# Weight pairs as four blocks of 512 KB, loaded with four 4 KB runs per partition

### Which function is being tuned?

```python
def _layer(x, c, w_ada, b_ada, w_in, w_pool_grp, pool_scale, sinks, w_pool_up, w_attn_up, w_out, ln_g, ln_b):
    mod = jax.nn.silu(c) @ w_ada + b_ada                 # w_ada 2048 x 6144
    shift, scale, gate = jnp.split(mod, 3, axis=-1)
    u = x * (1 + scale[:, None, :]) + shift[:, None, :]  # x 1 x 1024 x 2048
    h = u @ w_in                                         # w_in 2048 x 8704
    p_in, p_gate, q, k, v, a_gate, g_merge = jnp.split(h, [...], axis=-1)
    y_pool = _pool_mixer(p_in, w_pool_grp, pool_scale) * jax.nn.silu(p_gate)
    y_attn = _sliding_window_attention(q, k, v, sinks) * jax.nn.silu(a_gate)
    g_pool, g_attn = jnp.split(jax.nn.sigmoid(g_merge), N_BRANCHES, axis=-1)
    merged = g_pool * (y_pool @ w_pool_up) + g_attn * (y_attn @ w_attn_up)
    out = merged @ w_out
    return _layernorm(DEEPNORM_ALPHA * x + gate[:, None, :] * out, ln_g, ln_b)
```

### Which lines change?

The tiles that are loaded singly stay in a tensor of the old form, now shorter (`w_single`, still with PAD). The 66 pairs move to a tensor `w_pairs` of shape [66, 4, 128, 1024]: each pair is 2 MB in one piece, made of four blocks of 512 KB, and each block holds 4 KB for every partition. The load of a pair has the same destination as before, and reads four runs of 4 KB for each partition, 512 KB apart. The number of loads, their sizes, their order and their waits stay.

```diff
+SEGS = 4
+SEG = 2 * TILE // SEGS
...
-def hybrid_layer(nc, xt, cols_in, ln_in, w_rows, w_grp, out):
+def hybrid_layer(nc, xt, cols_in, ln_in, w_pairs, w_rows, w_grp, out):
...
-        w_stream = w_rows[:, 0:len(STREAM) * TILE].rearrange("p (n t) -> p n t", t=TILE)
+        w_single = w_rows[:, 0:(len(STREAM) - PAIRED + HEAD) * TILE].rearrange("p (n t) -> p n t", t=TILE)
...
                     if n % 2 == 0:
                         slot_free(n)
                         slot_free(n + 1)
-                        sp.dma_start(raw[:, n % RAW:n % RAW + 2], w_stream[:, n:n + 2]
+                        pair = raw[:, n % RAW:n % RAW + 2].rearrange("p n t -> p (n t)")
+                        sp.dma_start(pair.rearrange("p (s t) -> p s t", s=SEGS),
+                                     w_pairs[(n - HEAD) // 2].rearrange("s p t -> p s t")
                                      ).then_inc(pair_landed[n // 2 % PAIRS], 16)
...
-                    sp.dma_start(raw[:, n % RAW], w_stream[:, n]).then_inc(landed[alone(n) % RAW], 16)
+                    sp.dma_start(raw[:, n % RAW], w_single[:, alone(n)]).then_inc(landed[alone(n) % RAW], 16)
...
-    w_stream = np.zeros((P, len(STREAM) * TILE + PAD), np.float32)
-    for m, (kind, n) in enumerate(STREAM):
-        w_stream[:, m * TILE:(m + 1) * TILE] = w_mod[n] if kind == "mod" else by_stage[WEIGHTS[n][0]](*WEIGHTS[n][1:])
+    tiles = [w_mod[n] if kind == "mod" else by_stage[WEIGHTS[n][0]](*WEIGHTS[n][1:]) for kind, n in STREAM]
+    single = np.stack(tiles[:HEAD] + tiles[PAIRED:], 1).reshape(P, -1)
+    w_single = flat(np.concatenate([single, np.zeros((P, PAD))], axis=1))
+    pairs = np.stack(tiles[HEAD:PAIRED]).reshape(-1, 2, P, TILE).transpose(0, 2, 1, 3)
+    w_pairs = flat(pairs.reshape(-1, P, SEGS, SEG).transpose(0, 2, 1, 3))
```

More of the change, by code:

```diff
@@ L366, in _ @@
                 if tile == ("w", NW - 1):
-                    sp.dma_start(raw[:, n % RAW, 0:FRONT], w_stream[:, n, 0:FRONT]).then_inc(landed[alone(n) % RAW], 16)
+                    sp.dma_start(raw[:, n % RAW, 0:FRONT], w_single[:, alone(n), 0:FRONT]).then_inc(landed[alone(n) % RAW], 16)
                 elif tile == ("mod", 3 * NK - 1):
                     for i in range(LAST_PARTS):
-                        sp.dma_start(raw[:, n % RAW, part_cols(i)], w_stream[:, n, part_cols(i)]
+                        sp.dma_start(raw[:, n % RAW, part_cols(i)], w_single[:, alone(n), part_cols(i)]
                                      ).then_inc(part_landed[i], 16)
@@ L373, in _ @@
                     for h in range(2):
-                        sp.dma_start(raw[:, w % RAW, half_cols(h)], w_stream[:, w, half_cols(h)]
+                        sp.dma_start(raw[:, w % RAW, half_cols(h)], w_single[:, alone(w), half_cols(h)]
                                      ).then_inc(half_landed[h], 16)
                 else:
-                    sp.dma_start(raw[:, n % RAW], w_stream[:, n]).then_inc(landed[alone(n) % RAW], 16)
+                    sp.dma_start(raw[:, n % RAW], w_single[:, alone(n)]).then_inc(landed[alone(n) % RAW], 16)
             def store(n):
@@ L1197 @@
     ln_in = flat(np.concatenate([np.repeat(ln_mid, 3, axis=0), row_consts], axis=1))
-    shared = {"ln_in": ln_in, "w_stream": w_stream, "w_grp": w_g}
+    shared = {"ln_in": ln_in, "w_pairs": w_pairs, "w_single": w_single, "w_grp": w_g}
     x = np.asarray(x)[0]
@@ L1210 @@
     tensors = {name: nc.dram_tensor(name, a.shape, F32, kind="ExternalInput").ap() for name, a in per_core[0].items()}
-    names = ("xt", "cols", "ln_in", "w_stream", "w_grp")
+    names = ("xt", "cols", "ln_in", "w_pairs", "w_single", "w_grp")
     out = nc.dram_tensor("out", [D // NB, T, NB], F32, kind="ExternalOutput").ap()
```

### Where does the old version spend its time?

How to read it: one execution, slowest core, us unless ns; L and a number is a source line. 1 busy time by engine, 2 the same in 40 slices (tenths; PEclk the granted TensorE clock), 3 DMA queues, 4 the chain that set the end, 5 groups by cost and what they waited for, 6 DMA issues and landing times.

```text
span 481.3 us, 4277 instructions; the slowest of 8 cores (478.7 to 481.3 us)
## 1 busy us (share of the span) xinstructions
PE 416.6 (87%) x1651; PEld 270.9 (56%) x1651; DVE 328.3 (68%) x322; ACT 186.4 (39%) x198; POOL 5.3 (1%) x26
## 2 busy tenths in 40 slices
PE   2884897697789869999899898987999999999994
PEld 2832332242233323677576687865778777777682
DVE  0455266526626460497998988688877789998876
ACT  1500020000000002665657655445667766666402
POOL 4000000000000000000000000000000000000000
PEclk9997887788778786889999989998999999999998
DMA  7999999999999999999999999999999999999982
GB/s 221 331 343 350 345 347 342 342 350 345 346 343 338 339 346 347 339 313 340 345 345 345 349 346 346 343 346 349 349 343 346 340 331 345 346 344 338 336 296 88
DMA packets 13423, 159.80 MB, mean 332 GB/s; under 512 B 1494, under 2 KB 1622, under 8 KB 2780
## 3 DMA queue, kind: packets, MB, share of 16 engines
q1 hardware_dynamic: 12816, 157.03, 95.2%
q10 hardware_dynamic: 588, 2.51, 1.5%
HBM read 158.49 MB, written 1.05 MB: 331 GB/s over the span
## 4 chain that ended last, share of the span: by engine, by line
DMA 46%; PE 32%; DVE 13%; ACT 4%; issue 4%; SPq 0%; DVEq 0%; ACTq 0%
DMA raw<-w_stream 45%; PE ps L916 7%; PE ps L928 5%; DVE lo L620 5%; PE ps L867 4%; ACT hi L439 4%; PE ps L879 3%; DVE raw L597 3%; PE ps L862 3%; PE ps L863 3%; PE ps L1092 3%; DMA columns_sb<-cols 2%; PE ps L918 1%; PE ps L921 1%; PE ps L874 1%
## 5 line engine op out<-in xcount | busy, mean ns | idle before, releaser
L620 DVE TENSOR_TENSOR lo<-raw,hi 128x2048 fp32r<-128x2048 f32 x72 | 163.7, 2288 | 50.3 <-ACT hi L439 50.1
L439 ACT CAST hi<-raw 128x2048 fp32r<-128x2048 f32 x72 | 135.2, 1906 | 92.8 <-DMA raw<-w_stream 87.2
L597 DVE CUSTOM_DVE_ANT_0 raw<-raw,c,columns_sb 128x2048 f32<-128x2048 f32 x47 | 110.3, 2348 | 81.9 <-DMA raw<-w_stream 75.6
L916 PE MATMUL ps<-raw,x_in 128*128 128x512 f32 x128 | 79.8, 781 | 32.1 <-DVE x_in L637 16.8
L862 PE MATMUL ps<-hi,u_own 128*128 128x512 f32 x224 | 92.9, 415 | 7.4 <-ACT hi L439 7.0
L863 PE MATMUL ps<-hi,u_own 128*128 128x512 f32 x224 | 89.9, 401 | 0.0
L916 PEld LDWEIGHTS ps<-raw,x_in 128*128 128x128 f32 x128 | 30.0, 246 | 74.9 <-issue 55.4
L867 PE MATMUL ps<-lo,u_own 128*128 128x512 f32 x224 | 63.4, 405 | 7.1 <-DVE lo L620 6.8
L862 PEld LDWEIGHTS ps<-hi,u_own 128*128 128x128 f32 x224 | 43.5, 194 | 21.4 <-issue 9.4
L867 PEld LDWEIGHTS ps<-lo,u_own 128*128 128x128 f32 x224 | 41.0, 191 | 23.4 <-DVE lo L620 15.7
L460 ACT CAST u_own<-x_in 128x128 fp32r<-128x128 f32 x16 | 4.8, 298 | 126.7 <-DVE x_in L637 126.7
(11 more groups left out here) (127 smaller groups left out, 273.1 us busy)
## 6 DMA issues: line engine op xcount, KB each, us to landing
raw<-w_stream SPq DMA_DIRECT2D x66, 2048.0 KB, 16.0
raw<-w_stream SPq DMA_DIRECT2D x14, 1024.0 KB, 15.3
x_in<-xt ACTq DMA_DIRECT2D x2, 1024.0 KB, 17.5
raw<-w_stream SPq DMA_DIRECT2D x3, 512.0 KB, 7.4
arena<-w_grp SPq DMA_DIRECT2D x1, 1024.0 KB, 13.2
out<-z SPq DMA_DIRECT2D x3, 256.0 KB, 2.1
raw<-w_stream SPq DMA_DIRECT2D x2, 256.0 KB, 7.2
out<-z ACTq DMA_DIRECT2D x1, 256.0 KB, 2.6
```

The lines of the kernel that those rows point to most:

```text
L439: nc.scalar.copy(hi[:, m % HI], raw[:, slot(("w", m))]).then_inc(w_hi, 1)
L597: nc.vector.tensor_tensor_reduce(out=tile, in0=tile, in1=c2[:], scale=0.5, scalar=bias[:, n:n + 1], op0=ALU.mult, op1=ALU.add, accum_out=m ...
L620: nc.vector.tensor_tensor(lo[:, s], raw[:, s], hi[:, m % HI].bitcast(F32), ALU.subtract).then_inc(w_lo, 1)
L916: nc.tensor.matmul(ps[:, bank], u_full[:, k, T:], raw[:, s, n * NB:(n + 1) * NB], start=k == 0, stop=k == NK - 1)
```

### What were the times without the change?

| what | value |
|---|---|
| time, median of 3 runs | 484.42 us (482.91 to 484.58) |
| the profiled execution's own time | 483.01 us |
| its span, slowest core | 481.3 us (all cores 478.7 to 481.3 us) |
| busy: PE, DVE, ACT | 416.6 us (87%), 328.3 us (68%), 186.4 us (39%) |
| DMA: packets, bytes, mean rate | 13423, 159.80 MB, 332 GB/s |
| DMA queue of the weights: packets, MB, share of 16 engines | 12816, 157.03, 95.2% |
| mean granted TensorE clock of the slowest core | 0.903 |

### What happened to the run time?

The edit cost 4.5% of the run time.

The changed kernel takes 505.23 us (median of 10 runs, 504.07 to 508.36). The kernel before took 484.22 us beside it. The ratio is 1.0451, with a 95% interval of 1.0427 to 1.0474: slower, by 21 us. The profiled execution spans 503.7 us.

A forecast was written before the change was run, and what follows sets the result against it. The prediction took the weight stream to bound the kernel from 20 us to about 445 us. Of 7 us gained by pairs at 350 GB/s it took 4.5 us off: 484.4 - 4.5 = 479.9 us, range 472.5 to 497.0 us.

The forecast's parts named there:

- That the weight stream sets the time: From 20 us to about 445 us, weight loads bound the kernel: 138.4 MB of pairs at 344 GB/s take 402 us.
- One per cent of rate is 4.0 us: On the path of the pair loads, each per cent of rate was said to change the time by 4.0 us.
- That no byte, load or wait is removed or added: In the 66 pair loads, only run length (16 KB to four of 4 KB) and place in memory change.
- Piece length alone seems to matter little: Early in the kernel, single tiles in 8 KB pieces moved 346 GB/s, as much as pairs of 16 KB.
- That the layout can help, up to the 350 GB/s of the best slices: Pair loads held at 350 GB/s would take 395 us, 7 us less; 4.5 us of it was counted.
- The way to a slower kernel: Short pieces slow the pairs to 334 GB/s, 414 us; kernel 496.4 us; chance of slower by over 0.5%: 0.34.

### Why was the prediction wrong?

The change made the kernel 4.5% slower (484.22 to 505.23 us), where 479.9 us had been forecast, with a range up to 497.0 us. The main cause is the shorter runs: the same 138.4 MB in four packets of 4 KB instead of one of 16 KB. With all four combinations on one chip (the kernel before 488.9 us there), 4 KB runs in rows at the old distance took 500.5 us (+11.7 us); the move into 2 MB pieces, with 16 KB runs, took 493.2 us (+4.4 us, by its interval 0.25 to 1.85% of the time); both together, the changed kernel, 506.7 us (+17.8 us). So about two thirds of the loss on that chip are the runs, about a quarter the place, and 1.7 us are not assigned. With the pieces on both sides, the step from 16 KB to 4 KB runs is 13.5 us. The loss of 4.5% itself was measured elsewhere (3.8% on this chip), and the split is taken over from here.

**That the weight stream sets the time: right.** Loads were 45% of the chain that ended last and are 55% now. With the pairs at 343.5 GB/s before and 327.5 GB/s after, bytes over rate alone give 20 us, and 21 us were measured. "One per cent of rate is 4.0 us" was nearly right: 4.7% less rate makes 19 us by it, and 21 us were measured.

**That no byte, load or wait is removed or added: right, and too short.** The prediction counted loads and bytes, but not packets. The queue of the weights went from 12,816 to 38,160 packets, a number that follows from the diff (66 x 128 x 3 more).

**"Piece length alone seems to matter little": wrong, and this is the step that failed.** It rested on one window of 8 us, from 28 to 36 us, where 346 GB/s were read as the rate of single tiles in 8 KB pieces. By then pairs had been issued for 8 us (the first at 20.3 us), so the window is a short mixed one and does not show single tiles alone. The same window of the changed kernel, whose single tiles are as before and whose pairs are not, moved 333 GB/s. The stretch ahead of it, 12 to 28 us, where mostly 8 KB pieces arrive, moved 334 GB/s, the late single tiles moved 334 GB/s too, and the stretch with pieces of 4 KB and 2 KB 301 GB/s at a share of 0.98. Three windows pointed the other way, and the one that agreed with the forecast was taken. Not that these rates were a good price: pairs in 8 KB runs ran hardly slower than in 16 KB runs (1.0148 against 1.0130 of the time before), so the 334 GB/s of the single tiles had other causes as well. What the runs showed in place of "matters little" is a cost of 11.7 to 13.5 us for 4 KB runs on one chip.

The Trainium skill, "DMA: Bandwidth & Descriptors", section "Why small descriptors are slow (HBM only)", states a fixed overhead of about 3 cycles for each packet beside one cycle for every 32 bytes. By that, an estimate: four packets of 4 KB take 4 x 131 = 524 cycles and one of 16 KB takes 515, 1.7% more, or 7 us of 402. The runs show 11.7 us in rows and 13.5 us in 2 MB pieces on one chip, and 7.1 us on another (504.5 us with 4 KB runs in padded blocks against 497.4 us with 16 KB runs). The estimate has the size of the smallest of these; no run here shows that this mechanism is the one. What the runs do show is that the distance between the runs is not needed for the loss: with the four runs of a partition only 512 bytes apart the kernel took 504.6 us, and the changed kernel beside it, with 512 KB between them, 506.2 us, within each other's intervals.

**That the layout can help, up to the 350 GB/s of the best slices: wrong.** Pairs that lie together, with the run length left at 16 KB, were 1.05% slower than rows over a megabyte apart (interval 0.25 to 1.85%), and 1.3% on another chip. No long stretch held 350 GB/s: from 160 to 440 us the eight cores of the kernel before moved 343 to 344 GB/s. The Trainium skill, "DMA: Bandwidth & Descriptors", section "Latency and other measured facts", tells of slow copies when the rows of the partitions stand at a large power of two from one another, and names padding or a contiguous layout as remedies. The old rows stood at 1,250,560 bytes, which is no such distance, and the contiguous pieces won nothing here. In the changed kernel it is the four runs of one partition that stand at such a distance, 512 KB. Padding its blocks did not remove the loss: 504.5 us is still 7.1 us over the 16 KB runs on that chip.

**The way to a slower kernel was named, with its size too small.** It had short pieces at 334 GB/s and 496.4 us. The mechanism was the right one; the term is mis-sized, as the slowest core ran at 327.5 GB/s. The cost of the place was not in this sum at all. Part of that cost is that the cores become uneven: in the profiled execution of the changed kernel they end 10.6 us apart (2.6 us before), and only the last counts.

**What stays open.** Whether the cost of more packets arises in the DMA engines or in the memory was not separated. The cost of the place includes that of a second tensor for the single tiles, which was never added alone. Nor was it shown why the cores end unevenly. Blocks of 512 KB leave them 5.7 to 12.5 us apart, the same blocks with 5,376 bytes of pad 2.4 to 2.6 us apart, so the spacing of the blocks may be part of it; but the two were not timed on one chip. A form with rows and 4 KB runs 264 KB apart was worst of all (522.1 us where the kernel before took 490.0 us). Its rows stood 1,086,720 bytes apart instead of 1,250,560, so these runs don't say whether the distance of the runs or that of the rows costs there.

### What carries over to other kernels?

In a kernel whose DMA engines are always occupied, count packets as well as bytes: going from 16 KB to 4 KB per packet cost 2.4 to 2.7% of the time on one chip (11.7 of 488.9 us in rows, 13.5 of 493.2 us in pieces). Keep what one partition gets from one load in a single run or in two (8 KB runs could not be told from 16 KB runs here), and don't expect that a compact layout in memory is faster than spaced rows. When a rate is read from the trace, take a stretch in which only the transfers in question are in flight, and take all such stretches, not the one that fits.

### What did the runs show of the hardware?

- The occupied share of the DMA engines tells little of their rate: it stood at 0.98 to 1.00 at 343, 337, 332 and 322 GB/s.
- 25,344 more packets of the same total bytes cost 11.7 us in the rows on one chip. Spread over 16 engines that is 1,584 packets each and 7.4 ns per packet; in 2 MB pieces on the same chip 13.5 us, or 8.5 ns; in padded pieces on another chip 7.1 us, or 4.5 ns.
- The same kernel (the one before) took 483.4, 484.2, 488.9 and 490.0 us on different occasions, a difference of 1.4%, as large as one of the effects under study. The 1.05% of the 2 MB pieces could only be read beside runs on the same chip. The changed kernel varied less, 505.2, 506.2 and 506.7 us, so its loss in per cent (4.5, 4.6 and 3.8) follows mostly what the kernel before took on the same occasion.
- With the same amount of work on each core, the end times of the cores differ with where the data stand: 2.0 to 4.2 us apart with rows and 4 KB runs close together, 2.4 to 2.6 us with padded blocks, 5.7 to 12.5 us with blocks of 512 KB, 11.5 to 17.5 us with rows and runs 264 KB apart. Part of it is the chip: the kernel before ended 1.5 to 4.4 us apart on one and 4.7 to 8.6 us on another.
